# Attention halves of output tiles 2 and 3 moved into the state-space output stage

**Profile.** The page is one execution under the profiler, slowest core; times in us unless marked ns, Lnnn a source line. Parts: engine busy times, 40 slices in busy tenths (PEclk is TensorE's granted clock), DMA queues, the critical chain, the costliest instruction groups (busy, mean ns, idle before and its releaser), DMA issues.

```text
span 876.8 us, 15258 instructions
## 1 busy us (share of the span) xinstructions
PE 764.4 (87%) x5062; PEld 483.3 (55%) x5063; DVE 320.9 (37%) x777; ACT 213.5 (24%) x448; POOL 166.8 (19%) x380
## 2 busy tenths in 40 slices
PE   5999975799999991999998869888999999999873
PEld 2555554567554561666664536545666666666441
DVE  4888768860225364222221112111222122221216
ACT  3201253401251221122221212212222222222213
POOL 2033012300002002222222212222222222222200
PEclk9999987995789995899998969989999999999997
DMA  8302080170862349899999999999999968999957
GB/s 311 129 0 112 31 108 23 21 229 1 258 283 102 158 155 401 333 419 415 418 416 418 416 419 419 417 420 416 420 412 398 412 272 330 416 419 413 419 216 293
DMA packets 62740, 255.80 MB, mean 292 GB/s; under 512 B 20026, under 2 KB 25018, under 8 KB 39616
## 3 DMA queue, kind: packets, MB, share of 16 engines
q1 hardware_dynamic: 55680, 242.86, 70.9%
q0 software_dynamic: 6240, 11.46, 3.5%
q10 hardware_dynamic: 768, 0.72, 0.2%
HBM read 241.38 MB, written 22.30 MB: 301 GB/s over the span
## 4 chain that ended last, share of the span: by engine, by line
PE 60%; DMA 13%; SPq 13%; DVE 8%; ACT 3%; issue 2%; POOLq 0%; POOL 0%; DVEq 0%; ACTq 0%
PE pair L972 15%; PE pair L994 10%; PE pair L758 8%; PE pair L621 7%; SPq L346 5%; SPq L349 4%; DMA slot<-in_w_exp_down 4%; SPq L337 4%; DMA slot<-in_w_exp_up 3%; PE pair L973 3%; DMA kv_row<-in_w_exp_down 3%; PE pair L869 2%; PE pair L946 2%; PE pair L622 2%; PE pair L683 2%
## 5 line engine op out<-in xcount | busy, mean ns | idle before, releaser
L973 PE MATMUL pair<-slot,probs 128*64 128x256 f32 x800 | 181.3, 385 | 0.0
L972 PE MATMUL pair<-slot,probs 128*64 128x256 f32 x576 | 131.8, 388 | 5.4 <-issue 3.9
L1666 DVE TENSOR_TENSOR sums<-iota_t,sums 128x640 bf16<-128x640 f32 x38 | 32.0, 841 | 284.8 <-POOL sums L560 278.7
L973 PEld LDWEIGHTS pair<-slot,probs 128*64 128x64 f32 x800 | 110.6, 139 | 2.2 <-issue 2.1
L994 PE MATMUL pair<-slot,sums 128*64 128x512 f32 x400 | 96.2, 623 | 13.8 <-DMA slot<-in_w_exp_down 10.3
L972 PEld LDWEIGHTS pair<-slot,probs 128*64 128x64 f32 x576 | 80.4, 140 | 41.7 <-issue 13.0
L621 PE MATMUL pair<-reg_h,slot 128*128 128x512 f32 x160 | 84.4, 610 | 12.6 <-DMA slot<-in_w_in_qkv 10.1
L973 PE MATMUL pair<-reg_f,probs 128*64 128x256 f32 x384 | 84.9, 379 | 0.0
L536 POOL DMA_INDIRECT probs<-hf_scr,row_u x38 | 40.1, 1056 | 205.4 <-DVE row_u L1678 118.1
L972 PE MATMUL pair<-reg_h,probs 128*64 128x256 f32 x352 | 77.8, 379 | 0.1
L544 POOL DMA_INDIRECT y_scr<-sums,y_now x40 | 41.9, 1047 | 187.5 <-ACT sums L1211 130.0
(11 more groups left out here) (378 smaller groups left out, 1084.3 us busy)
## 6 DMA issues: line engine op xcount, KB each, us to landing
slot<-in_w_exp_up SPq DMA_DIRECT2D x22, 2048.0 KB, 24.5
slot<-in_w_exp_down SPq DMA_DIRECT2D x44, 1024.0 KB, 24.0
slot<-in_w_exp_gate SPq DMA_DIRECT2D x16, 2048.0 KB, 27.5
reg_f<-in_w_exp_up SPq DMA_DIRECT2D x10, 2048.0 KB, 26.9
reg_h<-in_w_exp_gate SPq DMA_DIRECT2D x8, 2048.0 KB, 26.5
reg_x<-in_w_exp_gate SPq DMA_DIRECT2D x8, 2048.0 KB, 29.1
reg_h<-in_w_exp_down SPq DMA_DIRECT2D x10, 512.0 KB, 22.9
reg_f<-in_w_exp_down SPq DMA_DIRECT2D x10, 512.0 KB, 21.8
```

The source lines that it names most:

```text
L972: pe.matmul(gu[j][0:TT], lhs, gate_w[g][:, h, c, out], start=n == 0, stop=n == KD - 1)
L973: ins = pe.matmul(gu[j][TT:P], lhs, up_w[q][:, h, c, out], start=n == 0, stop=n == KD - 1)
```

**Old kernel.**

| what | value |
|---|---|
| time, median of 3 executions | 882.65 us (881.65, 882.65, 886.45) |
| span of the profiled execution, its own time from first to last instruction | 876.8 us |
| TensorE busy | 764.4 us (87%) |
| VectorE, ScalarE, GpSimd busy | 320.9, 213.5, 166.8 us |
| mean granted TensorE clock | 0.930 |
| HBM over the span | 301 GB/s |
| chain that ended last | TensorE 60%, DMA 13%, its queue 13%, VectorE 8% |

**Computes.**

```python
q, k, v, u = split(rmsnorm(x) @ w_in)          # 512 | 128 | 128 | 512 columns
a = sink_attention(q, k, v)                    # prompt: chunks of 64 in a window of 128; streams: cached keys
h = associative_scan(abar, bbar @ u)           # 32 groups of 16 channels, complex state of 64
y = gelu(Re(c @ h) + d * u)
s = y * sigmoid(y @ w_glu + b_glu)
x = x + concat(rmsnorm(a) * g_attn, rmsnorm(s) * g_ssm) @ w_out
f = moe(rmsnorm(x))                            # top 1 of 4 groups, then top 2 of 8 SwiGLU experts
out = rmsnorm(x + f) * g_final
```

**Modification.** Units 2 and 3 are no longer multiplied inside the decode attention and behind the GLU, but in the state-space output: one matmul of unit 2 after the first quarter, then one matmul after each step, and two after the last step of a quarter, sixteen in all. They go to PSUM pairs 0 and 1, which the decode attention needs again, so ScalarE copies each finished unit to SBUF (`held`), one between the quarters and one at their end. VectorE adds them to the residual rows from there, once those rows have been loaded. `held` lies in the slot of the first expert's gate weights, whose load moves behind these additions. Unit 4 is now the first after the GLU, and the squares of the state-space part are summed behind it.

```diff
-OP_PAIR = (0, 1, 2, 0, 2, 1, 2, 1, 2, 1)
+OP_PAIR = (0, 1, 0, 1, 2, 1, 2, 1, 2, 1)
+        held = [slot[0][:, 1024 * i:1024 * i + 1024] for i in range(2)]
...
             sp.wait_ge(s["y_ps"], 8)
-            load_gate(0, 0)
             load_up(0, 0)
             load_down(0, 0)
...
+            sp.wait_ge(s["op_out"], 4)
+            load_gate(0, 0)
             sp.wait_ge(s["glu_ps"], GB)
...
                             if j == 3 and i == 1:
                                 ins.then_inc(s["y_ps"], 1)
+                    if q == 0 and j == 3:
+                        out_step(2, 0, 0)
+                    elif q >= 1:
+                        for d in range(5 * q - 4 + j, 5 * q - 3 + j + j // 3):
+                            out_step(2 + d // 8, d // 4 % 2, d % 4)
...
-            def out_project(t, n):
+            def out_step(t, n, k):
                 i, m = t % NT, t // NT
                 left = (attn_t, mix_t)[m]
-                if n == 0 and t >= 2:
-                    earlier = [u + 1 for u in range(t) if OP_PAIR[u] == OP_PAIR[t]]
-                    if earlier:
-                        pe.wait_ge(s["op_out"], earlier[-1])
+                if n == 0 and k == 0:
+                    if t in (2, 3):
+                        pe.wait_ge(s["op_out"], t - 1)
+                        pe.wait_ge(s["attn_done"], t + 1)
+                    elif t == 4:
+                        pe.wait_ge(s["y_out_done"], 8)
+                    elif t >= 6:
+                        pe.wait_ge(s["op_out"], t - 1)
+                ins = pe.matmul(pp[OP_PAIR[t]][:, n, :], left[:, k, P * i:P * i + P],
+                                (w_att, w_ssm)[m][:, k, 512 * n:512 * n + 512], start=k == 0, stop=k == GB - 1)
+                if n == 1 and k == GB - 1:
+                    ins.then_inc(s["op_ps"], 1)
+
+            def out_project(t, n):
                 for k in range(GB):
...
+                    out_step(t, n, k)
...
-            pe.wait_ge(s["op_out"], 2)
+            pe.wait_ge(s["held_done"], 1)
             for j in range(3):
                 bs = range(3 * j, min(3 * j + 3, NB))
                 if j == 2:
-                    pe.wait_ge(s["y_out_done"], 8)
-                    out_project(2, 0)
                     pe.wait_ge(s["exp_done"], 9)
...
+                if j == 0:
+                    pe.wait_ge(s["held_done"], 2)
...
-                if j == 1:
-                    out_project(2, 1)
...
-            for t in range(3, 2 * NT):
+            for t in range(4, 2 * NT):
                 i = t - NT
-                if t == 3:
-                    pe.wait_ge(s["sig_done"], GB - 1)
...
-                if t == 3:
+                if t == 4:
...
+            def hold(i):
+                act.wait_ge(s["op_ps"], i + 3)
+                act.copy(held[i], pp[i][:].rearrange("p b n -> p (b n)")).then_inc(s["held_done"], 1)
+
             for h in range(8):
+                if h == 4:
+                    hold(0)
                 ssm_copy(h)
+            hold(1)
...
+            dve.wait_ge(s["in_resid"], 32)
+            op_out(2)
+            op_out(3)
             group_norm(1, stat[:, 1, NT - 1:NT], pp[3][:, 1, NT - 1:NT])
...
-            dve.wait_ge(s["in_resid"], 32)
             dve.wait_ge(s["in_rows"], 64)
```

More of the change, by code:

```diff
@@ L249, in build @@
             y_copied fin_out fin_sq fin_ms fin_sqrt fin_done sc_read base_step place_ready rows_done
-            pow_ready ffn_ms ffn_sqrt fin_ss diag_done summed sq_sum rot_done w_r_done lg_read""".split()
+            pow_ready ffn_ms ffn_sqrt fin_ss diag_done summed sq_sum rot_done w_r_done lg_read held_done""".split()
         names += [f"{n}_in{q}" for n, held in (("gate", 4), ("up", 3), ("down", 3)) for q in range(held)]
@@ L1512, in op_out @@
                 i, m = t % NT, t // NT
-                dve.wait_ge(s["op_ps"], t + 1)
-                stt(resid[:, i, :], pp[OP_PAIR[t]][:].rearrange("p b n -> p (b n)"), stat[:, 1 + m, i:i + 1],
+                if t in (2, 3):
+                    dve.wait_ge(s["held_done"], t - 1)
+                else:
+                    dve.wait_ge(s["op_ps"], t + 1)
+                stt(resid[:, i, :], held[t - 2] if t in (2, 3) else pp[OP_PAIR[t]][:].rearrange("p b n -> p (b n)"), stat[:, 1 + m, i:i + 1],
                     resid[:, i, :], ALU.mult, ALU.add).then_inc(s["op_out"], 1)
@@ L1643, in route @@
                     ins.then_inc(s["pair_done"], 1)
-            for t in range(2, 2 * NT):
+            for t in range(4, 2 * NT):
                 i, m = t % NT, t // NT
-                if t == 3:
+                op_out(t)
+                if t == 4:
                     group_norm(2, stat[:, 2, :], pp[3][:, 1, NT:2 * NT])
-                op_out(t)
                 if m == 1:
```

**Estimate beforehand.** The prediction took TensorE to bound the kernel where the change acts. From 186.7 us to unit 3's end it set 36.8 + 20.8 + 20.6 = 78.2 us against 85.6 us, and forecast 874.5 us, range 868 to 882.

**Outcome.** Run time went down by 0.93%.

The changed kernel takes 874.49 us, the median of five executions (872.03 to 876.10), against 882.65 us before (879.92 to 886.45). The ratio is 0.9907, with a 95% interval of 0.9878 to 0.9936: faster by 0.9%, or some 8 us. The profiled execution took 874.49 us, with a span of 872.8 us and a mean granted clock of 0.938.

What follows compares the result with a forecast made beforehand.

Steps and rivals of the forecast that it cites:

- the dense matmuls keep the clock up: State-space output: the inserted dense matmuls keep the grant high, though not perfectly; at 0.9 the stage takes 36.8 us.
- The value at full clock: State-space output with both units: 19.4 + 2 x 6.87 = 33.1 us, against 31.1 us for the stage alone.
- the three waits for copies hide behind the inserted matmuls: State-space output: the copies that the stage waited for hide behind the inserted matmuls; no separate size given.
- the decode attention would be 20.8 us: Decode attention: loses 9.19 us of filler, keeps 17.8 us, and its exposed softmax and copy chain adds an estimated 3 us.
- the GLU stays at 20.6 us: GLU stage behind the decode attention: its length stays at 20.6 us.
- The sum: From 186.7 us to the end of unit 3: 85.6 us before, 78.2 us after, or 74.5 us at full clock.
- the work behind starts that much earlier: Rest of the router and expert work, with its weight loads: starts earlier by what the stages before it save.
- The first gate weights: Expert weight loads: gate weights deferred by the held units still land long before the first expert; no size given.
- unit 3 is gone from behind the GLU, 6.87 us: Behind the GLU: the 6.87 us of unit 3 there are gone.
- The rival, that the inserted matmuls fall under the low grant: State-space output: 33.1 us at 0.63 become 52.5 us, decode chain slow and exposed, about 892 us; slower by over 0.5%: chance 0.09.

**Why the prediction was right, and which terms were off.**

The cause of the gain is TensorE's clock: in the state-space output, where the change puts units 2 and 3 of the output projection, the granted clock went from 0.63 to 1.00. In the state-space output of the kernel before, the step of four channel pairs took 0.60 + 0.60 us until about 195 us, at the upper level of 2.4 GHz, and then about 1.07 + 1.08 us, at 1.2 GHz; its granted clock was 0.63 on average. TensorE had not been idle in that stage for longer than 0.84 us at a time before it fell. The chain of the kernel before, where it falls (start, us, engine, tile, line, how many):

```profile
194.04 0.60 PE pair L683 x8
194.65 0.92 PE pair L679 x4
195.57 1.08 PE pair L683 x8
196.65 1.07 PE pair L679 x4
```

With sixteen out-projection matmuls of 512 columns between the steps the granted clock was 1.00 from end to end, and the stage took 33.1 us with 13.75 us more work in it, against 31.1 us. The two runs that settle it: with the same matmuls as a block behind the stage, and not between its steps, the clock fell again (0.58) and the kernel took 889.28 us, slower than before the change; with sixteen useless matmuls added between the steps of the kernel before, and nothing moved, the clock was 1.00 and four stages with 13.75 us more work took 85.58 us where they had taken 85.68 us. That kernel took 883.07 us, where executions of the kernel before beside it had a median of 881.32 us.

One thing is not shown. The inserted matmuls also cover the three waits of 0.84 us, and in every run in which the clock held those waits were gone, so no run tells whether the matmuls or the missing waits kept the clock from falling. The traces show only that work without waits did not bring it back: between the second and the third wait of the kernel before (199.63 to 208.28 us) TensorE worked at the small steps for 8.65 us without a pause, at a granted clock of 0.50 throughout. The block of out-projection matmuls behind the stage began at 0.50 too, at 222.26 us, and ran at 1.00 from 226.00 us to its end.

Behind the rows stands the Trainium skill, page "TensorE: Matmul & The Clock Gate", section "Part 1: The HAM clock gate", which says that the gate acts "based on how busy the PE has been recently" and that it knows a half and a full rate. The trace agrees: stretches of the kernel before stand at a granted clock of 1.00 (186.70 to 191.33 us) or 0.50 (199.63 to 208.28 us), and half a step takes 0.60 us at the one and 1.07 us at the other. The same section lists the half rate as the state of an idle engine; here TensorE was busy for 28.59 of 31.10 us by the profile, and the rate fell nevertheless. The measurement decides: the profile's busy share does not tell whether the clock will hold.

The prediction said 874.5 us and the kernel took 874.49 us. That the two agree to a hundredth is luck: executions of this one kernel lie between 872.03 and 876.10 us, and the prediction's own sum, a gain of 7.4 us, gives 875.2 us. Point by point it was less exact:

- **That the dense matmuls keep the clock up: right, and stronger than priced.** The stage was put at 36.8 us, with a grant of 0.9; it took 33.1 us at 1.00. That is 3.7 us too much. The value at full clock, 33.1 us, stood in the text as well and was met. That the three waits for copies hide behind the inserted matmuls was right too: the stage has no idle time left, where it had 2.51 us.
- **That the decode attention would be 20.8 us: off by 3.0 us the other way.** It took 23.8 us. The prediction subtracted the 9.19 us of unit 2 and added 3 us for exposed waits. Exposed waits rose by 3.55 us (idle time 5.19 us against 1.64 us), which was about right. What it left out was that unit 2's matmuls had been holding up the clock here too. Without them the three groups of products with the values take 4.91, 4.91 and 3.22 us at a granted clock of 0.50, together 13.04 us; before, they took 3.87, 3.07 and 2.94 us, together 9.88 us. All six traces fit: the decode attention ran at 0.75 and 0.83 in the two kernels with unit 2 inside it, and at 0.59 to 0.64 in the four without.
- **That the GLU stays at 20.6 us: off by 0.6 us.** It took 21.2 us, 1.21 us of it idle. The first sigmoid waits, through the last attention norm, behind the additions of units 2 and 3 to the residual rows, and these for the load of those rows, which VectorE did not need so early before. With the additions put behind the gating the GLU took 19.97 us without idle time.
- **The sum: right because the errors cancel.** It was 78.2 us and the trace has 78.15 us: 3.7 us too many in the first stage, 3.0 and 0.6 us too few in the next two.
- **That the work behind starts that much earlier: mostly.** Counted from the start of the state-space output, the first expert's first product came after 159.0 us instead of 164.9 us, 5.9 us earlier and not 7.5; the load of the routed rows ahead of it took 7.81 us instead of 6.45 us. The first gate weights, whose load the change puts off, were ordered at 255.6 us, took 7.8 us and were needed at 348.0 us, so they landed long before, as predicted.
- **That unit 3 is gone from behind the GLU, 6.87 us: true, but no gain of its own.** The work is only done elsewhere. With unit 2 alone between the steps and unit 3 back in its old place, the stages took 78.39 us, against 78.15 us, and the kernel 875.65 us.
- **The rival, that the inserted matmuls fall under the low grant, at about 892 us: it did not happen.** What came nearest was the block behind the stage, at 889.28 us.

The three groups of products with the values, kernel before, by stretches (length, busy times, granted clock in the third column from the end):

```profile
227.09:230.96 3.87, 3.87 (x25) 2.81 (x26) 1.48 (x7) 0.76 (x5) 0.00 (x0) 0.73 0.48 84
237.57:240.64 3.07, 3.07 (x25) 2.26 (x26) 0.00 (x0) 0.00 (x0) 0.00 (x0) 1.00 0.99 416
241.94:244.88 2.94, 2.94 (x17) 2.10 (x17) 0.00 (x0) 2.93 (x4) 0.00 (x0) 0.61 1.02 429
```

And the same in the changed kernel:

```profile
228.72:233.63 4.91, 4.91 (x25) 3.50 (x26) 1.08 (x6) 0.76 (x5) 0.00 (x0) 0.50 0.56 105
236.03:240.94 4.91, 4.91 (x25) 3.50 (x26) 0.00 (x0) 0.00 (x0) 0.00 (x0) 0.50 1.04 426
242.70:245.92 3.22, 3.22 (x16) 2.28 (x17) 0.00 (x0) 3.21 (x5) 0.00 (x0) 0.50 1.03 435
```

The second group shows it best: 25 matmuls, the same in both, 3.07 us at 1.00 right behind the second half of unit 2, and 4.91 us at 0.50 without it. In the kernel with the useless matmuls, which leaves unit 2 in its place, the group takes 3.07 us at 1.00 again.

From the start of the state-space output to the end of unit 3 the two traces show 85.7 us before and 78.15 us after. The balance of these 7.5 us: 9.2 us from state-space steps at full clock (28.59 us busy before, 16 x 1.21 = 19.4 us after), 2.5 us from three waits of 0.84 us that the inserted matmuls cover, 2.3 us because units 2 and 3 themselves run at full clock (16.06 against 13.75 us), 1.7 us from decode scores that begin at full clock (3.18 against 1.47 us). Against that 3.2 us for the products at half clock, 3.55 us of exposed waits and 1.2 us of idle time in the GLU. That is 15.7 less 7.95, or 7.75 us. The 0.2 us that remain are two smaller things of opposite sign: the transposes and last scores of the decode attention, 0.9 us longer, and the GLU's own matmuls, 0.6 us shorter.

**What to carry to other kernels.**

Where a stage of many small matmuls shows a granted clock well under 1, look for dense matmuls that have to be done anyway and set them between the small ones, not before or behind them: as a block they cost 15.51 us, between the steps the stage grew by 2.0 us. Price such a move at both ends, since the place that the dense matmuls leave can lose the clock that they held up; here the decode attention gave back 3.2 us of products and 3.55 us of waits. And when work is only moved, count it as moved: unit 3, gone from behind the GLU, was worth 0.24 us between two traces, and nothing that the whole times show (874.49 and 875.65 us).

**What the runs showed of the hardware.**

- Sixteen matmuls of 512 columns whose results nobody read, 13.75 us of work, cost nothing over the four stages from the state-space output to unit 3 (85.58 against 85.68 us): the granted clock of the first rose from 0.63 to 1.00 and that of the second from 0.75 to 0.83. The whole kernel was 0.4% slower (0.1% to 0.6%).
- Half as many held it too: with eight of them the stage ran at 1.00 for all of its 26.34 us. What about these matmuls holds the clock, or whether covering the three waits would do, was not tried.
- One and the same stage lost a different amount in two kernels that had the same instructions in it: the state-space output alone took 31.10 us at 0.63 in the kernel before and 33.11 us at 0.58 in the one with the block behind. In the first the clock stayed up for two more steps behind the first wait of 0.84 us, in the second it was down right behind it. What such a stage loses is not a fixed number.
